# Moving a sum over partitions by one set of products, and the reciprocals that read it by one pair, in two MLPs

## The chip, the cores and the metric

The kernel runs on one core of a Trainium2 chip. The metric is the device time of one launch in microseconds (us); the time of a kernel is the median of its runs.

## The reference

One inference step through two layers of a hybrid decoder, for a prompt of 512 positions and 8 samples of one position each, all in float32. Layer 0 mixes dilated-window attention and gated linear attention, layer 1 is a Mamba-2 mixer. After each mixer stands an MLP, and the two MLPs are what the change touches:

```python
def rms_norm(x, w):
    y = x * lax.rsqrt(jnp.mean(x * x, axis=-1, keepdims=True) + EPS)
    return y * w

def sq_relu_mlp(h, w_up, w_down):
    u = jnp.maximum(h @ w_up, 0)
    return (u * u) @ w_down

h = h + sq_relu_mlp(rms_norm(h, norm_mlp), w_up, w_down)     # D_MODEL 1024, D_FF 4096
```

The factor of `rms_norm` is one number per position. Squared ReLU takes that factor out as its square, so the MLP can run on `h * w` without the factor, and what comes down is multiplied by 1 / (mean(h*h) + EPS): a reciprocal and no root.

## The kernel before

Activations lie with features on the 128 partitions and the 520 positions (512 + 8) in the free dimension, cut in two halves of 260 (`LO`). `h` holds 8 blocks of 128 features, `hn` the same blocks times the norm's weights. Weights come from memory in units of 512 KB into `ring`, 8 slots; SyncE issues the load of a slot when TensorE has counted the unit in it as done (`units_multiplied`).

Each MLP runs in two chunks (`c` = 0, 1) of 2048 hidden features: 8 steps of the up-projection (`f` = 0 to 7, a pair of units each), then 4 of the down-projection (`j`, two pairs of units each). A step is what `quad` issues (L944): seven products in place of eight block products, in the order 1, 6, 5, 7, 2, 3, 4 (a Strassen scheme of Winograd's form). "Set f" below is the seven products of up-step f of chunk 0, "pair f" the work of VectorE (`up(c, f)`) and ScalarE on it. Each of the products of an up-step is 4 matmuls of 128x128 by 128x260, which the trace shows as 8. They go to five accumulator banks: products 1 and 2 to bank 4, 6 to bank 5, 3 and 5 to bank 6, 7 to bank 7, 4 to bank 0. VectorE adds the banks into `u2`, `u3` and the four quarters of `hid`, ScalarE makes them `relu` and squared, and VectorE forms from them the sums that the down-projection wants (`pair_hid`, one pair later). In the middle of each pair VectorE also forms the weight sums of two steps on (`sum_weights`, four instructions of 128x512). All engines follow a program order written out by hand; semaphores join them. `may_start` (L909) holds the waits of TensorE ahead of each product, which ask for the read of the bank's last content.

Beside this the norm's factor is made in chunk 0. After pair f (f < `SQUARES_IN` = 4) ScalarE squares two blocks of `h` into `hsq` (`squared_late`, L1160), behind its work on the pair's last quarter, and VectorE adds them to `rstd` (`add_square`, L1481), behind its own last instruction of the pair. When all 8 are added, TensorE sums them over the partitions by two matmuls with a matrix of ones into banks 1 and 2, which nothing else in the MLP uses (`norm`, L554, called at L961, source line L558 in the trace); it waits there for `squares_added`. VectorE then makes `std`, the reciprocal of mean plus EPS, in two halves, and sets `rstd` to zero (L1853 to L1858). The first reader of `std` is the first step of the down-projection; `rstd` is next used in chunk 1.

The lines around the change on TensorE and on VectorE:

```python
quad(n + f, (w + f,), up_operand, pairs if c == 0 and f == 0 else None)
if c == 0 and f == SQUARES_IN - 1:
    norm(r, SUMS)
```
```python
if c == 0 and f == SQUARES_IN:
    for i, (cols, _) in enumerate(MATMULS):
        dve.wait_ge(norm_summed, 2 * r + i + 1)
```

Of the kernel before, what the change touches and what calls it, by code (L numbers as in the profile page):

```python
# [90 lines left out]
SQUARES_IN = 4  # L91
# [53 lines left out]
def build(nc, A):  # L145
    ctx = ExitStack()
    with ctx:
        sems = {}

        def sem(name):  # L150
            if name not in sems:
                sems[name] = ctx.enter_context(nc.semaphore(name))
            return sems[name]
# [4 lines left out]
        def flat(ap):  # L158

            names = "abcd"[:len(ap.shape) - 1]  # L160
            return ap.rearrange(f"p {' '.join(names)} -> p ({' '.join(names)})")
# [106 lines left out]
        c = ExitStack()  # L268
# [72 lines left out]
        def loads(base, w, m):  # L341
            u = 2 * w + m
            return 16 * (base[u % RING] + u // RING + 1)
# [4 lines left out]
        def turns_before(n):  # L348

            return n // 2  # L350
# [180 lines left out]
        def _(pe):  # L531
# [22 lines left out]
            def norm(r, banks=B[4:6]):  # L554

                pe.wait_ge(squares_added, (r + 1) * DC)
                for bank, (cols, _) in zip(banks, MATMULS):
                    mm(bank[:, 0:cols.stop - cols.start], ones, rstd[:, cols], start=True, stop=True).then_inc(  # L558
                        norm_summed, 1)
# [340 lines left out]
            def mlp(layer, r, base, t_before):  # L900

                def weight(m, w, q):

                    s, (even, odd) = w % WSLOTS, (2 * q, 2 * q + 1)
                    return {1: ring[:, 2 * s, even], 2: ring[:, 2 * s, odd], 3: ssum[:, s, 2, q],
                            4: ring[:, 2 * s + 1, odd], 5: ssum[:, s, 0, q], 6: ssum[:, s, 1, q],
                            7: ring[:, 2 * s + 1, even]}[m]

                def may_start(m, n):  # L909

                    if m == 2:
                        pe.wait_ge(sem("p1_copied"), n + 1)
                    elif m == 3:
                        pe.wait_ge(sem("banks_read"), 5 * n + READ["c22"])
                    elif m == 1 and n:
                        pe.wait_ge(sem("c11_read"), n)
                    elif n:
                        pe.wait_ge(sem("banks_read"), 5 * n - 5 + READ[{6: "u2", 5: "c12", 7: "u3", 4: "c21"}[m]])
                    if m == 4 and n == layer * QUADS:
                        for t in (t_before - 2, t_before - 1):  # L920
                            pe.wait_ge(copied[t % 2], turns_before(t) + 1)

                def product(m, n, ws, operand, pairs, ready=None):

                    bank = {1: XB, 2: XB, 3: ZB, 4: VB, 5: ZB, 6: YB, 7: WB}[m]
                    every = len(ws) * (DC // 2)
                    if pairs[0] == 0:
                        may_start(m, n)
                    for q in pairs:
                        w = ws[q // (DC // 2)]  # L930
                        if ready is not None:
                            pe.wait_ge(*ready(q))
                        if m in (1, 2, 4):
                            pe.wait_ge(ring_in[2 * (w % WSLOTS) + (m == 4)], loads(base, w, m == 4))
                        else:
                            pe.wait_ge(sem("weights_summed"), layer * CHUNKS * WQ + w + 1)
                        x = mm(bank[:, 0:LO], weight(m, w, q % (DC // 2)), operand(m, q),  # L937
                               start=q == 0 and m not in (2, 3), stop=q == every - 1, skip_group_check=True)
                    if pairs[-1] == every - 1 and m != ORDER[-1]:
                        x.then_inc(sem("products"), 1)  # L940
                    return x

                def quad(n, ws, operand, first=None):

                    every = range(len(ws) * (DC // 2))
                    left = every
                    if first is not None:
                        for m in (1, 6, 5, 7):
                            product(m, n, ws, operand, every[:-1], first)
                        left = every[-1:]  # L950
                    for m in ORDER:
                        x = product(m, n, ws, operand, left if m in (1, 6, 5, 7) else every, first)
                    x.then_inc(units_multiplied, 2 * len(ws))

                for c in range(CHUNKS):
                    n, w = layer * QUADS + c * (FQ + DQ), c * WQ
                    for f in range(FQ):
                        pairs = lambda q: (sem("hn_paired"), layer * (DC // 2) + q + 1)
                        quad(n + f, (w + f,), up_operand, pairs if c == 0 and f == 0 else None)
                        if c == 0 and f == SQUARES_IN - 1:  # L960
                            norm(r, SUMS)  # L961
                    pairs = lambda q: (sem("hid_paired"), (layer * CHUNKS + c) * FQ + q + 1)
                    for j in range(DQ):
                        ws = [w + FQ + KW * j + i for i in range(KW)]
                        quad(n + FQ + j, ws, down_operand, pairs if j == 0 else None)

            mlp(0, 1, BASE0, T_DT)

            norm(2)
# [160 lines left out]
            for j in range(AHEAD, DC):  # L1130
                n = T_OUT1 + AHEAD + j
                bank_free(n)
                for part in range(CI // D):
# [3 lines left out]
                    unit(w, n, s, load + (2 * j + part) // RING + 1, yout, first=part * DC, start=part == 0,  # L1137
                         last=part == 1)
            mlp(1, 3, BASE1, T_END)
            norm(4)  # L1140

# [333 lines left out]
        def _(dve):  # L1475
# [5 lines left out]
            def add_square(r, k, late=False):  # L1481

                dve.wait_ge(squares, k + (r * DC + 1))
                if not (r == 0 and isinstance(k, int) and k == 0):
                    dve.wait_ge(squares_added, k + r * DC)
                V.tensor_tensor(rstd[:], rstd[:], hsq[:, k % 2] if late else hn[:, k], ALU.add).then_inc(  # L1486
                    squares_added, 1)
# [283 lines left out]
            def pair_hid(f, total):  # L1771

                dve.wait_ge(sem("hid_squared"), 4 * total)
                do(V.tensor_tensor(hid[:, f, 3:5], hid[:, f, 1:3], hid[:, f, 0:2], ALU.subtract))
                do(V.tensor_tensor(hid[:, f, 1], hid[:, f, 2], hid[:, f, 3], ALU.subtract))
                do(V.tensor_tensor(hid[:, f, 6], hid[:, f, 1], hid[:, f, 5], ALU.subtract), "hid_paired")

            def mlp(layer, r, base):
# [25 lines left out]
                def up(c, f):  # L1804

                    n, w = layer * QUADS + c * (FQ + DQ) + f, c * WQ + f
                    sums(n)
                    if f:
                        pair_hid(f - 1, (layer * CHUNKS + c) * FQ + f)
                    nothing = lambda: None  # L1810
                    outs(n, w + 1, hid[:, f, 2], hid[:, f, 1], hid[:, f, 5], lambda: sum_weights(base, w + 2), nothing,
                         nothing)
# [34 lines left out]
                for c in range(CHUNKS):  # L1847
                    for f in range(FQ):
                        up(c, f)
                        if c == 0 and f < SQUARES_IN:  # L1850
                            add_square(r, 2 * f, True)
                            add_square(r, 2 * f + 1, True)
                        if c == 0 and f == SQUARES_IN:  # L1853
                            for i, (cols, _) in enumerate(MATMULS):
                                dve.wait_ge(norm_summed, 2 * r + i + 1)
                                do(V.tensor_scalar(std[:, cols], B[1 + i][:, 0:LO], 1.0 / D, EPS, ALU.mult, ALU.add))
                                do(V.reciprocal(std[:, cols], std[:, cols]))
                            do(V.memset(rstd[:], 0.0))  # L1858
                    pair_hid(FQ - 1, (layer * CHUNKS + c + 1) * FQ)
                    for j in range(DQ):  # L1860
                        down(c, j)
# [43 lines left out]
            dve.wait_ge(hn_ready, HN_BEFORE[1] + DC)  # L1905
            pair_hn(DC // 2 - 1)
            mlp(0, 1, BASE0)


# [10 lines left out]
            f = lambda i: flat(dtmp[:, i])  # L1920
# [228 lines left out]
            dve.wait_ge(hn_ready, HN_BEFORE[3] + DC)  # L2149
            pair_hn(DC // 2 - 1)  # L2150
            mlp(1, 3, BASE1)
            dve.wait_ge(hn_ready, HN_BEFORE[4] + DC)
            for cols, _ in MATMULS:
# [153 lines left out]
```

## Time and profile before

| | before |
|---|---|
| median of 3 runs | 1839.95 us (1839.89, 1839.95, 1843.37) |
| profiled execution, whole | 1841.68 us |
| profiled execution, span from first to last instruction | 1839.8 us |
| mean granted TensorE clock | 0.975 of full speed |
| TensorE busy with matmuls | 1759.2 us (96%) |
| VectorE busy | 1013.6 us (55%) |
| ScalarE busy | 399.8 us (22%) |

The profiled execution's 1841.68 us is its span and 1.9 us around it. Engines are named PE (TensorE matmuls), PEld (its weight loads), DVE (VectorE), ACT (ScalarE), POOL (GpSimd) and SP (SyncE). L558 is line 558 of the kernel. In the trace a source line can be that of a helper: L937 is every matmul of the two MLPs.

### The profile page before, as it was taken

To read this page: it belongs to the slowest core of one execution; us is meant where nothing else is said; L and a number is where in the kernel's file an instruction comes from. 1 tells how busy PE (TensorE), PEld (TensorE's weight loads), DVE (VectorE), ACT (ScalarE), POOL (GpSimd) and SP (SyncE) were. 2 spreads that over 40 slices of the span, in tenths; PEclk is the share of its full clock that TensorE was granted. 3 is DMA by queue.
4 is the path that set the end of the run, shared out by engine and by line. 5 is a ranking of instruction groups with operands and counts; after the bars stand their busy time and mean duration, and the time that the engine had idled before them with its cause. 6 is when DMAs were issued, how large, how long until landed. Compare 5 with 4: busy or idle time off the path is not lost.

```text
span 1839.8 us, 22734 instructions
## 1 busy us (share of the span) xinstructions
PE 1759.2 (96%) x8378; PEld 1473.5 (80%) x8378; DVE 1013.6 (55%) x1877; ACT 399.8 (22%) x980; POOL 129.4 (7%) x205
## 2 busy tenths in 40 slices
PE   6999999899999999999999999999999999999994
PEld 5776747777788888887888888888888788888884
DVE  4443773546554354545577878777632564355453
ACT  2322002113310032001333244432211320022100
POOL 1000210000000000000110111110100000000001
PEclk9999998889999999997999999999999999999997
DMA  7211531015546756441343333433222333443211
GB/s 269 69 58 47 175 128 47 25 48 194 211 155 228 282 198 252 174 168 36 128 152 129 140 114 128 151 142 133 98 103 92 137 115 115 160 161 137 112 49 47
DMA packets 50246, 244.23 MB, mean 133 GB/s; under 512 B 7624, under 2 KB 10776, under 8 KB 45040
## 3 DMA queue, kind: packets, MB, share of 16 engines
q1 hardware_dynamic: 37392, 123.75, 19.8%
q0 software_dynamic: 12624, 119.21, 16.9%
q8 instruction: 59, 0.97, 0.2%
q14 instruction: 27, 0.22, 0.0%
q10 hardware_dynamic: 144, 0.09, 0.0%
HBM read 227.56 MB, written 82.53 MB: 169 GB/s over the span
## 4 chain that ended last, share of the span: by engine, by line
PE 92%; DVE 4%; ACT 1%; DMA 1%; issue 1%; DVEq 0%; POOL 0%; ACTq 0%; SPq 0%
PE bank L937 42%; PE bank L543 34%; PE bank L1104 2%; PE bank L1026 1%; PE bank L645 1%; PE bank L629 1%; PE bank L1010 1%; PE bank L1031 1%; PE bank L688 1%; DMA ring<-units 1%; PE bank L779 1%; DVE rstd L1486 1%; PE bank L1040 1%; PE bank L1074 0%; PE bank L989 0%
## 5 line engine op out<-in xcount | busy, mean ns | idle before, releaser
L543 PE MATMUL bank<-hn,ring 128*128 128x260 f32 x2304 | 550.3, 393 | 5.5 <-DVE hn L1505 4.5
L543 PEld LDWEIGHTS bank<-hn,ring 128*128 128x128 f32 x2304 | 434.4, 194 | 78.3 <-issue 15.1
L937 PE MATMUL bank<-hid,ring 128*128 128x260 f32 x1024 | 231.0, 382 | 0.0
L937 PEld LDWEIGHTS bank<-hid,ring 128*128 128x128 f32 x1024 | 194.6, 190 | 29.9
L937 PE MATMUL bank<-hid,ssum 128*128 128x260 f32 x768 | 174.2, 382 | 0.0
L937 PEld LDWEIGHTS bank<-hid,ssum 128*128 128x128 f32 x768 | 145.9, 190 | 22.4
L937 PE MATMUL bank<-hn,ring 128*128 128x260 f32 x512 | 124.9, 386 | 1.8 <-DVE hnt L1769 1.8
L937 PE MATMUL bank<-hnt,ring 128*128 128x260 f32 x512 | 123.0, 382 | 0.0
L937 PE MATMUL bank<-hnt,ssum 128*128 128x260 f32 x512 | 118.2, 383 | 1.7 <-DVE hid L1798 1.7
L1789 DVE TENSOR_TENSOR u<-bank,p1c 128x260 f32<-128x260 f32 x48 | 20.6, 429 | 172.8 <-PE bank L937 170.8
L937 PEld LDWEIGHTS bank<-hn,ring 128*128 128x128 f32 x512 | 98.1, 192 | 17.5 <-DVE hnt L1769 2.2
L937 PEld LDWEIGHTS bank<-hnt,ssum 128*128 128x128 f32 x512 | 97.5, 191 | 17.1 <-DVE hid L1798 2.1
L937 PEld LDWEIGHTS bank<-hnt,ring 128*128 128x128 f32 x512 | 97.3, 190 | 14.9
L1311 ACT ACTIVATE hid<-hid 128x260 f32<-128x260 f32 x96 | 40.5, 421 | 253.8 <-DVE hid L1795 175.3
L1794 DVE TENSOR_TENSOR u<-bank,u 128x260 f32<-128x260 f32 x48 | 20.6, 429 | 122.5 <-PE bank L937 122.4
L1956 DVE SCALAR_TENSOR_TENSOR conv<-xe,pg,conv 128x512 f32<-128x512 f32 x96 | 72.2, 752 | 3.4
L1323 ACT ACTIVATE p1c<-bank 128x260 f32<-128x260 f32 x48 | 18.5, 385 | 249.1 <-PE bank L937 249.1
L543 PE MATMUL bank<-mixT,ring 128*128 128x260 f32 x224 | 58.6, 423 | 5.7 <-DVE h L1741 5.6
L937 PE MATMUL bank<-hn,ssum 128*128 128x260 f32 x256 | 61.5, 383 | 0.2
L543 PEld LDWEIGHTS bank<-mixT,ring 128*128 128x128 f32 x224 | 46.6, 212 | 18.7 <-DVE h L1741 7.4
L1755 DVE TENSOR_TENSOR ssum<-ring 128x512 f32<-128x512 f32 x64 | 44.3, 692 | 28.4 <-DMA ring<-units 26.4
L543 PE MATMUL bank<-yout,ring 128*128 128x260 f32 x256 | 56.3, 382 | 0.0
(352 smaller groups left out, 2125.8 us busy)
## 6 DMA issues: line engine op xcount, KB each, us to landing
ring<-units SPq DMA_DIRECT2D x224, 512.0 KB, 4.3
seg<-cums POOLq DMA_DIRECT2D x8, 1024.0 KB, 4.8
ss<-ssm POOLq DMA_DIRECT2D x8, 1024.0 KB, 7.6
xb<-sxs POOLq DMA_DIRECT2D x8, 1024.0 KB, 4.9
out_ssm<-ss POOLq DMA_DIRECT2D x8, 1024.0 KB, 5.9
out_win_k<-cache_k POOLq DMA_DIRECT2D x8, 1022.0 KB, 8.9
out_win_v<-cache_v POOLq DMA_DIRECT2D x8, 1022.0 KB, 6.6
gath<-cache_k POOLq DMA_DIRECT2D x12, 256.0 KB, 5.2
```

The costliest lines, as they stand in the source:

```text
L543: x = mm(half(n), ring[:, s, k], src[:, first + k, cols], start=start and k == blocks[0], stop=last and k == blocks[-1])
L629: mm(B[4 + j][:, 0:(j + 1) * P], qr[rows, j * P:(j + 1) * P], kr[rows, 0:(j + 1) * P], start=True, stop=True).then_inc(sem("scored"), 1)
L645: mm(B[7][AD * e:AD * e + AD, kt * P:TP], vtok[:, kt, AD * e:AD * e + AD], pt[:, PT_AT[kt]:PT_AT[kt] + TP - kt * P], start=kt == 0, stop=k ...
L688: x = mm(B[5][rows, :], spt[:, i, b, :], slot[n % SLOTS][:, i], start=False, stop=b % (NB // 2) == NB // 2 - 1 and i == NBR - 1, skip_grou ...
L937: x = mm(bank[:, 0:LO], weight(m, w, q % (DC // 2)), operand(m, q), start=q == 0 and m not in (2, 3), stop=q == every - 1, skip_group_chec ...
L1104: x = mm(bank(n), ring[:, w, k], yout[:, part * DC + k, cols], start=part == 0 and k == 0, stop=part == 1 and k == DC - 3, skip_group_chec ...
L1311: ins = run(out, src, ACT.Relu)
L1323: run(p1c[:], B[4][:, 0:LO], ACT.Copy).then_inc(sem("p1_copied"), 1)
L1755: first = tick(V.tensor_tensor(ssum[:, s, 0], a21, a22, ALU.add), "vec_step")
L1789: do(V.tensor_tensor(u2[:], B[5][:, 0:LO], p1c[:], ALU.add), "banks_read")
L1794: do(V.tensor_tensor(u3[:], B[7][:, 0:LO], u2[:], ALU.add), "banks_read")
L1956: cdo(V.scalar_tensor_tensor(out, xe[:, j, tap:tap + TP], pg[:, d, 4 * j + tap:4 * j + tap + 1], out, ALU.mult, ALU.add), "taps_done" if t ...
```

## The change

TensorE's sum over the partitions is issued after set 4 of the products where it was issued after set 3, and VectorE's two additions of EPS, two reciprocals and one memset after pair 5 where they were after pair 4. Nothing is added or removed; the squares themselves and their additions to `rstd` stay where they are. It holds in both MLPs.

```diff
@@ TensorE, mlp
                         quad(n + f, (w + f,), up_operand, pairs if c == 0 and f == 0 else None)
-                        if c == 0 and f == SQUARES_IN - 1:
+                        if c == 0 and f == SQUARES_IN:
                             norm(r, SUMS)
@@ VectorE, mlp
                         if c == 0 and f < SQUARES_IN:
                             add_square(r, 2 * f, True)
                             add_square(r, 2 * f + 1, True)
-                        if c == 0 and f == SQUARES_IN:
+                        if c == 0 and f == SQUARES_IN + 1:
                             for i, (cols, _) in enumerate(MATMULS):
                                 dve.wait_ge(norm_summed, 2 * r + i + 1)
                                 do(V.tensor_scalar(std[:, cols], B[1 + i][:, 0:LO], 1.0 / D, EPS, ALU.mult, ALU.add))
```

## Rows read from the trace of the kernel before

**Rows 1.** The page: busy time by engine; shares of the chain that ended last.
```profile
PE 1759.2 (96%) x8378; PEld 1473.5 (80%) x8378; DVE 1013.6 (55%) x1877; ACT 399.8 (22%) x980; POOL 129.4 (7%) x205
...
PE 92%; DVE 4%; ACT 1%; DMA 1%; issue 1%; DVEq 0%; POOL 0%; ACTq 0%; SPq 0%
```

**Rows 2.** Waits of TensorE in the whole span: us in total, times, longest.
```profile
PE bank L558 <- DVE rstd L1486: 25.7, 5, 12.0
...
PE bank L937 <- DVE hid L1798: 1.7, 1, 1.7
```

**Rows 3.** Timeline of TensorE, layer 0, then 1: start, us; idle before, releaser.
```profile
460.71 1.92 PE L937 MATMUL bank<-hn,ring 128*128 128x260 f32 x8
...
476.76 1.14 PE L558 MATMUL bank<-rstd,normc 128*128 128x260 f32 x4 [3.61 <-DVE rstd L1486]
477.74 1.92 PE L937 MATMUL bank<-hn,ring 128*128 128x260 f32 x8
...
1467.24 1.14 PE L558 MATMUL bank<-rstd,normc 128*128 128x260 f32 x4 [3.61 <-DVE rstd L1486]
1468.22 3.53 PE L937 MATMUL bank<-hn,ring 128*128 128x260 f32 x8
```

**Rows 4.** Windows by set: length; busy (instructions) by engine; TensorE clock, DMA share, GB/s.
```profile
448.44:460.71 12.27, 12.27 (x57) 10.64 (x56) 7.60 (x14) 4.55 (x11) 0.49 (x1) 1.00 0.47 171
...
472.98:477.74 4.76, 1.15 (x5) 0.87 (x5) 1.82 (x3) 1.90 (x4) 0.97 (x2) 1.00 0.91 330
477.74:490.02 12.28, 12.28 (x58) 10.64 (x57) 5.77 (x11) 2.77 (x7) 0.00 (x0) 1.00 0.31 129
490.02:502.65 12.63, 12.54 (x58) 10.55 (x57) 11.10 (x17) 3.38 (x9) 0.49 (x1) 1.00 0.46 168
502.65:514.92 12.27, 12.27 (x57) 10.64 (x56) 6.20 (x12) 3.85 (x10) 0.97 (x2) 1.00 0.66 256
...
1463.47:1468.22 4.75, 1.14 (x5) 0.87 (x5) 1.82 (x3) 1.90 (x4) 0.00 (x0) 1.00 0.65 221
1468.22:1482.18 13.96, 13.96 (x57) 11.79 (x56) 5.77 (x11) 2.77 (x7) 0.00 (x0) 0.88 0.01 1
1482.18:1494.81 12.63, 12.54 (x57) 10.56 (x56) 11.10 (x17) 3.37 (x9) 0.49 (x1) 1.00 0.44 166
```

**Rows 5.** Windows inside layer 1's set 4, same columns.
```profile
1468.22:1471.54 3.32, 3.32 (x9) 2.55 (x8) 0.00 (x0) 0.00 (x0) 0.00 (x0) 0.52 0.00 0
1471.54:1475.17 3.63, 3.63 (x17) 3.16 (x16) 1.41 (x3) 0.39 (x1) 0.00 (x0) 0.97 0.00 0
```

**Rows 6.** Timeline of VectorE, layer 0, pairs 1 and 3.
```profile
450.66 1.51 DVE L1486 TENSOR_TENSOR rstd<-rstd,hsq 128x520 f32<-128x520 f32 x2 [1.52 <-ACT hsq L1164]
452.22 0.43 DVE L1789 TENSOR_TENSOR u<-bank,p1c 128x260 f32<-128x260 f32 x1
...
473.26 0.42 DVE L1801 TENSOR_TENSOR hid<-u,bank 128x260 f32<-128x260 f32 x1 [1.37 <-PE bank L937]
475.20 1.50 DVE L1486 TENSOR_TENSOR rstd<-rstd,hsq 128x520 f32<-128x520 f32 x2 [1.52 <-ACT hsq L1164]
```

**Rows 7.** Timeline of VectorE, layer 0, from the end of pair 4.
```profile
490.29 0.42 DVE L1801 TENSOR_TENSOR hid<-u,bank 128x260 f32<-128x260 f32 x1 [1.37 <-PE bank L937]
490.75 0.43 DVE L1856 TENSOR_SCALAR std<-bank 128x260 f32<-128x260 f32 x1
491.21 1.78 DVE L1857 RECIPROCAL std<-std 128x260 f32<-128x260 f32 x1
...
495.44 0.49 DVE L1858 MEMSET rstd<- 128x520 f32 x1 [0.18 <-PE bank L937]
...
498.55 0.43 DVE L1795 TENSOR_TENSOR hid<-bank,u 128x260 f32<-128x260 f32 x1
...
506.45 0.43 DVE L1789 TENSOR_TENSOR u<-bank,p1c 128x260 f32<-128x260 f32 x1 [3.11 <-PE bank L937]
```

**Rows 8.** Timeline of TensorE, layer 0, product 3 of set 5.
```profile
499.04 2.02 PE L937 MATMUL bank<-hn,ssum 128*128 128x260 f32 x8
```

**Rows 9.** Instructions that write or read the tile std: durations in ns, first and last start.
```profile
L1824 DVE TENSOR_TENSOR cq<-cq,std x48: 428/430/431, 542.4 to 1814.6; 128x260 f32<-128x260 f32 x48
```

**Rows 10.** The chain that ended last, layer 0, first step of chunk 1.
```profile
626.28 0.03 issue
626.31 13.58 DMA ring<-units
...
643.03 17.14 PE bank L937 x77
```

## The prediction

> **What bounds the kernel now.** The page first: TensorE is busy 96% of the span, and the chain of work that ended last lies on it for 92% [rows 1]. So a change is worth what it takes from, or adds to, TensorE's own idle time and its slow stretches; VectorE at 55% matters only where TensorE waits for it. Next the list of TensorE's waits. The largest is L558, the sum of squares over the partitions, waiting for L1486, the addition of squares on VectorE: 25.7 us in five waits [rows 2]. Five is once per norm, and the change touches two of the five, those inside the MLPs. The timeline of TensorE gives these two their size: 3.61 us of idle time in each MLP, ahead of L558 at 476.76 and at 1467.24 [rows 3]. The reader should see that this is no shortage of anything: the products of set 4 stand ready behind L558, held up only because TensorE's program order puts the sum ahead of them.
>
> Why is it late? TensorE reaches L558 right at the end of set 3. Only then can VectorE read the last bank (473.26), ScalarE square that quarter and then the last two blocks of `h`, and VectorE add them (475.20 and 1.50 us on) [rows 6]. This tail follows every one of the pairs 0 to 3, but after pairs 0 to 2 nobody waits for it. Last come the windows by set, which is where the terms are read: a set that nothing disturbs takes 12.27 us with TensorE busy all of it [rows 4].
>
> **The wait for the squares, layer 0.** Set 3 starts at 460.71, set 4 at 477.74: 17.03 us, of which 12.27 us is the set [rows 3, 4]. The other 4.76 us is its own window, with TensorE busy 1.15 us [rows 4]. In it the sum itself, from its start to that of set 4, takes 477.74 - 476.76 = 0.98 us [rows 3]. The sum stays, one set later, so the gain is 4.76 - 0.98 = 3.78 us. At its new place it asks for additions that ended at 475.20 + 1.50 = 476.70 [rows 6]; the end of set 4 without the wait is 472.98 + 12.27 = 485.25, so 8.5 us of cover. The cover would have to go altogether before it cost anything.
>
> Does set 4 run without a wait when it starts 4.76 us earlier? It then stands to VectorE and ScalarE as sets 1 to 3 do today, with a pair's additions behind its start. In set 2 these begin at 450.66, 2.22 us in, and `u2` follows at 452.22; TensorE is busy 12.27 of 12.27 us [rows 4, 6]. So additions at that place cost TensorE nothing. Term: 0, taken from that row.
>
> The sum's 0.98 us now comes behind a running pipeline, where its four matmuls might take no more than the share of a set, 4/56 x 12.27 = 0.88 us [rows 4]. That would gain another 0.1 us per MLP; I keep 0.98.
>
> **Layer 1.** The same window is 4.75 us and the sum 1468.22 - 1467.24 = 0.98 us, so 3.77 us [rows 3, 4]. Here something is added: set 4 takes 13.96 us in place of 12.28, at a granted clock of 0.88 [rows 4]. The first product takes 3.32 us at 0.52 of full speed, so nearly all of it at the 1.2 GHz level, and the next three are back at 2.4 GHz but for 3% [rows 5]. What TensorE did before the fall was to stand idle for 3.61 us and sum for 0.98 us. With the idle time gone nothing is left to lower the clock, as the sets of these rows that follow another directly show 1.00 [rows 4]. Gain: 13.96 - 12.28 = 1.68 us.
>
> Layer 0's equal wait cost no clock: its set 4 has 1.00 and 12.28 us [rows 4]. The Trainium skill (TensorE: Matmul & The Clock Gate, "Part 1: The HAM clock gate") says that an idle TensorE is put back to half clock, and that where the change lands differs from run to run of one kernel. The trace agrees as far as one of two equal waits was followed by the low clock; if both were, this page would add one more such loss to what is won, and if neither, take one away.
>
> **VectorE's reciprocals.** They move from the head of set 5 to that of set 6. From 490.75 to the memset's end at 495.44 + 0.49 = 495.93 VectorE is taken for 5.18 us [rows 7]. Queued behind it is `u2` of that set, then `pair_hid`, `u3` and the quarter whose read product 3 wants: L1795 ends at 498.98, and product 3 starts at 499.04, late [rows 7, 8]. The set takes 12.63 us, 0.36 us more than an undisturbed one, in both MLPs alike [rows 4]. After the change set 6 has the same work, and VectorE comes to it from pair 5, a pair without additions, as today it comes to set 5 from pair 4. So 0.36 us goes from set 5 and comes back in set 6: term 0. No row shows the reciprocals in set 6, so bounds: from -0.36 us, if VectorE comes early, to +1.5 us per MLP, if it were as late as after additions of 1.50 us [rows 6]. The row of set 5 is nearest.
>
> VectorE's wait for the sum is met long before. The sum would end near 485.25 + 1.1 us, and VectorE asks at the end of pair 5, a set later. Does the work still fit before the down-projection? In set 6 VectorE would be busy 11.1 of 12.63 us, in set 7 6.2 of 12.27, as in sets 5 and 6 now; already 506.45 finds it waiting 3.11 us for TensorE [rows 4, 7]. `std` is first read at 542.4 [rows 9], less the gain 538.6; it would be ready near 472.98 + 12.27 + 0.98 + 12.27 + 5.9 = 504.4. The moved instructions issue no DMA, and ScalarE, GpSimd and SyncE have none of them, so no queue is passed.
>
> **What runs with TensorE.** SyncE's loads and GpSimd's cache copies are issued on TensorE's count of units, so they move forward with it. One transfer shows on the chain: 13.58 us from 626.31, after which TensorE, having waited 1.7 us, goes on at 643.03 [rows 2, 10]. It was issued by TensorE's own progress, so it moves too: term 0. Were it fixed in time instead, layer 0's 3.78 us would be lost there.
>
> **The sum.** 3.78 + 3.77 + 1.68 = 9.23 us from the profiled execution's own 1841.68 us: 1832.45. The median of the runs is 1.73 us below the profiled execution, the size of one loss of clock (1.68 us), and the three runs with the profiled one stand at 1839.9, 1841.7 and 1843.4, steps of about that size. I estimate from this that the median run lost no clock in either MLP; then it gains 3.78 + 3.77 = 7.55: 1839.95 - 7.55 = 1832.40. Both ways give 1832.4, which is the forecast.
>
> **The rivals.**
> *The clock falls otherwise.* If the median run of before held one loss as the profile did, it gains 9.23: 1830.7; if it held two, 10.9: 1829.0. If the runs after lose clock once elsewhere, 1834.1. For: the runs of one kernel differ by 3.5 us. Against: 1839.9 came twice and looks like a floor.
> *The late set takes more.* The reciprocals cost 1.5 us more in each MLP: 1832.4 + 3.0 = 1835.4. For: no row has them in set 6. Against: the rows of set 5 in both layers, 12.63 us each.
> *The load of chunk 1 takes layer 0's part back:* 1832.4 + 3.8 = 1836.2. For: the 13.58 us is the one transfer on the chain in the MLPs. Against: it starts with TensorE's own count.
> *Slower: VectorE late at the hand-over.* The work now stands one set nearer to the down-projection, which waits for pair 7's sums. If none of the 5.18 us were caught up in sets 6 and 7, TensorE would wait that long in each MLP: 1832.4 + 10.4 = 1842.8. It decides from the point at which VectorE has less than 5.2 us free in the two sets. The rows give 1.5 + 6.1 us.
> *The change does nothing:* the wait has another cause than the squares, and TensorE stands as long after set 4: 1839.95. Against it is the releaser named in both MLPs [rows 3].
>
> **How the numbers follow.** Forecast 0.57, clock 0.25, late set 0.07, load 0.06, slower 0.02, nothing 0.03. About 0.2%, 3.7 us, is what a measurement of this kernel tells from no change, so faster means below 1836.3. Forecast, clock and late set are faster, the load's case stands on the border and is halved: 0.57 + 0.25 + 0.07 + 0.03 = 0.92. Same: 0.03 + 0.03 = 0.06. Slower: 0.02. The range takes in the clock's cases and most of the late set: 1829.0 to 1835.2, with some 0.85 inside.
>
> **What would show it.** In the changed kernel TensorE's waits name L558 three times, not five, for some 18.5 us. Set 4 follows set 3 after 12.3 us in both MLPs; L558 starts with no idle time ahead after set 4, and set 5 follows after 0.9 to 1.0 us at clock 1.00. Set 6 takes about 12.6 us, set 5 12.3. Wrong would be idle time at L558's new place, a set 6 above 13 us, or a first step of the down-projection that waits for `pair_hid`.

## The result, and the profile after

The changed kernel takes 1830.53 us, the median of 6 runs (1829.86 to 1835.14), against 1843.43 us of 6 runs of the kernel before (the three known ahead of the prediction and three more: 1844.57, 1846.64 and 1843.49). The medians lie 12.9 us apart; the ratio is 0.9937, with an interval of 0.9921 to 0.9954, which is faster by some 11.6 us. A second series gave 0.9943 (0.9923 to 0.9963). Two of all the runs below, one of e4 (4693.51 us) and one of e10 (2095.86 us), were disturbed far beyond all others and are in no figure here. The profiled execution takes 1832.44 us in place of 1841.68, 9.24 us less.

The page of the profile after: span, and busy time of the engines, which answers to [rows 1].

```profile
span 1830.5 us, 22734 instructions
...
PE 1755.9 (96%) x8378; PEld 1470.8 (80%) x8378; DVE 1013.5 (55%) x1877; ACT 398.5 (22%) x980; POOL 129.3 (7%) x205
```

The waits of TensorE (us in total, times, longest), to be read beside [rows 2]:

```profile
PE bank L558 <- DVE rstd L1486: 19.0, 3, 12.6
...
PE bank L937 <- DVE hid L1798: 2.4, 1, 2.4
```

Two of the five waits at L558 are gone; the three that stay belong to the other norms. The sum is 6.7 us less and not 2 x 3.61 = 7.2, because the longest of the three, at the start of the launch, took 12.6 us this time in place of 12.0. The second line is the wait behind the loads of chunk 1 in layer 0, which has grown from 1.7 to 2.4 us.

The timeline of TensorE around the sum, layer 0, then layer 1 (compare [rows 3]):

```profile
473.20 1.92 PE L937 MATMUL bank<-hn,ring 128*128 128x260 f32 x8
...
483.72 1.92 PE L937 MATMUL bank<-hnt,ring 128*128 128x260 f32 x8
485.47 1.04 PE L558 MATMUL bank<-rstd,normc 128*128 128x260 f32 x4
486.35 1.92 PE L937 MATMUL bank<-hn,ring 128*128 128x260 f32 x8
...
1472.59 1.04 PE L558 MATMUL bank<-rstd,normc 128*128 128x260 f32 x4
1473.47 1.92 PE L937 MATMUL bank<-hn,ring 128*128 128x260 f32 x8
```

No bracket stands behind L558: TensorE goes from set 4 into the sum and on into set 5, and the sum takes 0.88 us. The windows by set (length; busy and instructions by engine; granted clock of TensorE, DMA share, GB/s), layer 0's set 4, sum, sets 5, 6 and 7, then layer 1's set 4 and sum, which answer to [rows 4]:

```profile
473.20:485.47 12.27, 12.27 (x57) 10.64 (x56) 7.59 (x14) 4.54 (x11) 0.97 (x2) 1.00 0.67 258
485.47:486.35 0.88, 0.88 (x6) 0.76 (x5) 0.43 (x1) 0.15 (x1) 0.42 (x1) 1.00 0.00 0
486.35:498.62 12.27, 12.27 (x57) 10.64 (x56) 5.77 (x11) 3.45 (x9) 0.06 (x1) 1.00 0.43 171
498.62:511.25 12.63, 12.54 (x58) 10.56 (x57) 11.10 (x17) 3.38 (x9) 0.97 (x2) 1.00 0.65 251
511.25:523.52 12.27, 12.27 (x58) 10.64 (x57) 6.19 (x12) 3.83 (x10) 0.49 (x1) 1.00 0.46 172
1460.32:1472.59 12.27, 12.27 (x58) 10.64 (x56) 7.59 (x14) 4.54 (x11) 0.00 (x0) 1.00 0.25 87
1472.59:1473.47 0.88, 0.88 (x6) 0.76 (x5) 0.43 (x1) 0.15 (x1) 0.42 (x1) 1.00 0.00 0
```

Set 4 takes 12.27 us in both MLPs at full clock, the 12.63 us of the set in which VectorE comes late has moved from set 5 to set 6, and set 7 is undisturbed.

Where the 9.3 us between the two spans went, taken from the starts of the first product of each MLP and of the sum behind it (424.67, 826.94, 1414.38 and 1817.46 us before; 424.88, 823.93, 1411.22 and 1808.74 after): layer 0's MLP is 3.22 us shorter, layer 1's 5.56, the mixer between them 0.15 and the tail 0.58 shorter; the part ahead of layer 0's MLP is 0.21 us longer. Layer 0's 3.22 is the wait's 3.88 us (4.76 - 0.88) less the 0.7 us by which the wait for the loads grew. Layer 1's 5.56 is 3.87 us of wait and 1.68 us of low clock.

### The profile page after: what moved, and what is told of

Same layout as the page of the kernel before. It is cut to its first block, busy times and chain, and to the rows that moved or that the text cites. A ratio compares the mean times of both kernels' runs of the same rounds, so it can differ in the third digit from the quotient of the medians.

```text
span 1830.5 us, 22734 instructions
## 1 busy us (share of the span) xinstructions
PE 1755.9 (96%) x8378; PEld 1470.8 (80%) x8378; DVE 1013.5 (55%) x1877; ACT 398.5 (22%) x980; POOL 129.3 (7%) x205
## 4 chain that ended last, share of the span: by engine, by line
PE 92%; DVE 4%; DMA 1%; ACT 1%; issue 1%; DVEq 0%; POOL 0%; ACTq 0%; SPq 0%
PE bank L937 42%; PE bank L543 34%; PE bank L1104 2%; PE bank L1026 1%; PE bank L645 1%; PE bank L629 1%; PE bank L1010 1%; PE bank L688 1%; PE bank L1031 1%; DMA ring<-units 1%; PE bank L779 1%; PE bank L1040 1%; PE bank L1074 0%; PE bank L989 0%; DVE rstd L1486 0%
```

## The experiments

The theory: TensorE's wait for the last squares is the gain, 3.78 us in each MLP, with the low clock that may follow it; where the reciprocals stand counts for no more than 0.36 us. Its rivals: the reciprocals' place is the gain; the sum's place in TensorE's order matters in itself; the rest of the gain is clock lost anywhere. Each kernel was timed in five rounds beside the kernel before, on the same chip. The numbers e0 to e10 are the labels of the runs.

**The kernel before again (e0).** No edit.

> The kernel before once more, to see how often the wait at the sum costs clock. Theory (each of the two waits of 3.61 us is followed by a low clock of some 1.7 us in some runs and in others not): times on steps of about 1.7 us between 1840 and 1847, and a mean clock that falls as the time rises; in the trace the waits are 3.61 us in both MLPs, and set 4 takes either 12.3 or 14.0 us. Rival (the spread comes from elsewhere, a transfer or the other waits): set 4 takes the same in every trace.

Its 12 runs lie between 1838.54 and 1848.13 us, ratio 1.0004 (0.9991 to 1.0017). The trace shows the low clock in both MLPs this time. TensorE, layer 0 and layer 1, with the windows of layer 0's sum and set 4 behind them:

```profile
474.94 2.10 PE L558 MATMUL bank<-rstd,normc 128*128 128x260 f32 x4 [3.61 <-DVE rstd L1486]
476.83 3.67 PE L937 MATMUL bank<-hn,ring 128*128 128x260 f32 x8
...
1466.86 1.60 PE L558 MATMUL bank<-rstd,normc 128*128 128x260 f32 x4 [3.61 <-DVE rstd L1486]
1468.25 3.19 PE L937 MATMUL bank<-hn,ring 128*128 128x260 f32 x8
```
```profile
474.94:476.83 1.89, 1.89 (x4) 1.49 (x5) 0.00 (x0) 0.00 (x0) 0.00 (x0) 0.50 0.53 223
...
476.83:491.14 14.31, 14.31 (x57) 12.03 (x56) 5.77 (x11) 2.76 (x7) 0.00 (x0) 0.86 0.21 86
```

The wait is 3.61 us in every trace in which sum and squares stand as before (before, e0, e2), but what follows differs: here the sum itself already runs at 0.50 of full speed, the 1.2 GHz level, and the loss is (1.89 - 0.98) + (14.31 - 12.27) = 2.95 us in layer 0. In layer 1 it is (1.39 - 0.98) + (13.55 - 12.28) = 1.68 us. So the expected sizes of 12.3 or 14.0 us for set 4 were too neat, and the expected steps of 1.7 us are not there: the 71 times of the kernel before in the three series of these runs fill the stretch from 1838.5 to 1850.0 us, and below the two slowest no two neighbours are more than 0.8 us apart.

**The sum alone (e1).**

```diff
-                        if c == 0 and f == SQUARES_IN - 1:
+                        if c == 0 and f == SQUARES_IN:
                             norm(r, SUMS)
```

> Only TensorE's half: the sum over the partitions after set 4, the reciprocals after pair 4 as before. Theory (the gain is TensorE's wait for the squares and the clock that follows it): the whole gain of the change, at least 7.5 us by the waits and 9 to 12 with the clock; VectorE finds the sum just made when it asks, and set 5 starts 0.9 us later than without the sum, so product 3 of set 5 should not wait and set 5 should take 12.27, not 12.63 us. Rival (the gain comes from the reciprocals' new place): no more than 1 us of gain. Rival (VectorE then waits for the sum and holds up set 5): half the gain or less, set 5 above 14 us.

Median 1830.21 us, ratio 0.9924 (0.9908 to 0.9941): the whole gain. The windows of the sum and of sets 5 and 6, layer 0:

```profile
487.69:488.57 0.88, 0.88 (x6) 0.76 (x4) 0.57 (x2) 0.15 (x1) 0.42 (x1) 1.00 0.00 0
488.57:500.84 12.27, 12.27 (x57) 10.66 (x56) 10.52 (x16) 3.45 (x9) 0.06 (x1) 1.00 0.46 172
500.84:513.11 12.27, 12.27 (x57) 10.66 (x56) 6.19 (x12) 3.60 (x9) 0.96 (x2) 1.00 0.67 258
```

VectorE does its reciprocals at the head of set 5 (it starts on the first half at 488.42), and set 5 takes 12.27 us all the same. The sum, now between sets 4 and 5, puts off set 5 by 0.88 us, more than the 0.36 us by which VectorE came late. So the second half of the change isn't needed, and in the trace the first half alone is 0.36 us per MLP better than both; the times can't tell so small a difference.

**The reciprocals alone (e2).**

```diff
-                        if c == 0 and f == SQUARES_IN:
+                        if c == 0 and f == SQUARES_IN + 1:
                             for i, (cols, _) in enumerate(MATMULS):
```

> Only VectorE's half: the reciprocals after pair 5, the sum after set 3 as before. Theory: the time of the kernel before within 0.2%; TensorE waits 3.61 us at the sum in both MLPs, set 5 takes 12.27 and set 6 12.63 us. Rival (the reciprocals' place is the gain): 7 to 9 us faster.

Ratio 1.0001 (0.9986 to 1.0017): nothing. TensorE at the sum in layer 0, then the windows of sets 5 and 6:

```profile
477.26 2.10 PE L558 MATMUL bank<-rstd,normc 128*128 128x260 f32 x4 [3.61 <-DVE rstd L1486]
```
```profile
493.14:505.42 12.28, 12.28 (x58) 10.66 (x57) 6.19 (x12) 3.60 (x9) 0.49 (x1) 1.00 0.46 172
505.42:518.04 12.62, 12.53 (x57) 10.57 (x56) 11.10 (x17) 3.36 (x9) 0.96 (x2) 1.00 0.65 250
```

Both waits of 3.61 us are there, set 5 takes 12.28 and set 6 12.62 us. The rival that puts the gain on the reciprocals falls.

**The squares early (e3).** Sum and reciprocals as before; three, three and two squares after pairs 0, 1 and 2, on ScalarE and VectorE alike.

```diff
+SQUARES_OF = {0: (0, 1, 2), 1: (3, 4, 5), 2: (6, 7)}
...
-                        if c == 0 and f < SQUARES_IN:
-                            add_square(r, 2 * f, True)
-                            add_square(r, 2 * f + 1, True)
+                        if c == 0:
+                            for k in SQUARES_OF.get(f, ()):
+                                add_square(r, k, True)
```

> Sum and reciprocals where they were before, but the eight squares and additions after pairs 0, 1 and 2, three, three and two of them, so that none is left behind pair 3. Theory (what counts is that the last addition is done when TensorE reaches the sum): no wait at the sum, set 4 at 12.27 us; the gain of the change less what a third addition costs in sets 1 and 2, where product 3 may start up to 0.6 us late: 7 to 11 us faster than before. Rival (the place of the sum in TensorE's order costs in itself): no gain.

Ratio 0.9936 (0.9918 to 0.9954), the gain of the change by another way, with the sum at its old place. Its sum and sets 4 and 5:

```profile
474.17:475.05 0.88, 0.88 (x6) 0.76 (x5) 0.42 (x1) 0.15 (x1) 0.42 (x1) 1.00 0.00 0
475.05:487.32 12.27, 12.27 (x57) 10.64 (x56) 5.77 (x11) 3.45 (x9) 0.54 (x2) 1.00 0.66 256
487.32:499.95 12.63, 12.54 (x58) 10.56 (x57) 11.10 (x17) 3.37 (x9) 0.49 (x1) 1.00 0.43 168
```

The third addition, for which up to 0.6 us was expected in sets 1 and 2, costs nothing there: the windows of the two are 12.27 and 12.28 us. What counts is that the additions are done when TensorE arrives.

**Half the standstill (e4).** The kernel before with the sum behind the first product of set 4.

```diff
                     for m in ORDER:
                         x = product(m, n, ws, operand, left if m in (1, 6, 5, 7) else every, first)
+                        if m == 1 and after1 is not None:
+                            after1()
...
-                        if c == 0 and f == SQUARES_IN - 1:
-                            norm(r, SUMS)
+                        quad(n + f, (w + f,), up_operand, pairs if c == 0 and f == 0 else None,
+                             (lambda: norm(r, SUMS)) if c == 0 and f == SQUARES_IN else None)
```

> The kernel before with the sum inside set 4, behind its first product, so that TensorE has 1.75 us of work before it waits for the squares: the wait should be about 1.9 us in place of 3.61 us in each MLP. Theory (the low clock comes from the length of the standstill, and the median run of before pays for it in both MLPs): no low clock after a wait of 1.9 us, so 3.5 us of gain from the waits and 3.4 to 4.6 us from the clock, 7 to 8 us in all. Rival (any standstill at this place lowers the clock): 3.5 us of gain, with set 4 at 13.5 to 14.3 us as in the kernel before.

Ratio 0.9974 (0.9959 to 0.9989), some 4.8 us faster: between the two. The timeline, layer 0 and layer 1:

```profile
476.88 1.14 PE L558 MATMUL bank<-rstd,normc 128*128 128x260 f32 x4 [1.86 <-DVE rstd L1487]
477.86 3.67 PE L937 MATMUL bank<-hnt,ssum 128*128 128x260 f32 x16
...
1464.38 1.48 PE L558 MATMUL bank<-rstd,normc 128*128 128x260 f32 x4 [1.86 <-DVE rstd L1487]
1465.66 5.06 PE L937 MATMUL bank<-hnt,ssum 128*128 128x260 f32 x16
```

Windows of layer 1's sum and of the seven products behind it:

```profile
1464.38:1465.66 1.28, 1.28 (x5) 1.02 (x6) 0.00 (x0) 0.00 (x0) 0.00 (x0) 0.76 0.53 218
...
1465.66:1479.32 13.66, 13.66 (x58) 11.59 (x57) 7.19 (x14) 3.21 (x8) 0.49 (x1) 0.90 0.04 5
```

The wait is 1.86 us as expected, but in layer 1 the low clock follows it none the less (5.06 us for two products that take 3.67 at full clock), in layer 0 not. The loss in layer 1 is (1.28 - 0.98) + (13.66 - 12.27) = 1.69 us. So a standstill half as long doesn't save the clock for certain, and the theory's expectation of 7 to 8 us failed. How often the clock falls here one trace can't say.

**No standstill, old neighbourhood (e8).** The same with the sum behind the second product (`m == 6`).

> The kernel before with the sum behind the first two products of set 4, 3.5 us further on than before and 8.8 us earlier than in the changed kernel. Theory (the standstill alone is what costs, time and clock, and not the place of the sum): a wait of about 0.1 us, full clock in set 4 of both MLPs, times and mean clock like those of the changed kernel within 2 us. Rival (the chip loses clock at this place by itself): set 4 again at 13.5 us or more in one of the MLPs, 2 to 4 us slower than the changed kernel.

Ratio 0.9948 (0.9927 to 0.9968), the changed kernel in the same rounds 0.9943. The second product and the sum, layer 0, then layer 1:

```profile
482.34 1.92 PE L937 MATMUL bank<-hnt,ssum 128*128 128x260 f32 x8
484.37 1.14 PE L558 MATMUL bank<-rstd,normc 128*128 128x260 f32 x4
...
1467.70 1.92 PE L937 MATMUL bank<-hnt,ssum 128*128 128x260 f32 x8
1469.72 1.15 PE L558 MATMUL bank<-rstd,normc 128*128 128x260 f32 x4
```

The sum starts 2.03 us behind the product's start, where the next product comes after 1.75 us, so TensorE loses about 0.3 us; the timeline lists no wait. The products around it run at full clock in both MLPs, and the place in itself costs nothing.

**The reciprocals at the hand-over (e5).** The changed kernel with the block of the reciprocals moved behind the last `pair_hid` of chunk 0.

```diff
                     pair_hid(FQ - 1, (layer * CHUNKS + c + 1) * FQ)
+                    if c == 0:
+                        for i, (cols, _) in enumerate(MATMULS):
+                            dve.wait_ge(norm_summed, 2 * r + i + 1)
...
```

> The changed kernel with the reciprocals put off further, behind the last sums of pair 7, where VectorE now waits 10.1 us for TensorE. Theory (VectorE's lateness at product 3 is all that the reciprocals cost, 0.36 us per MLP, and there is room at the hand-over): sets 5, 6 and 7 take 12.27 us each, no new wait, some 0.7 us less than the changed kernel, within the noise of the times. Rival (late at the hand-over): TensorE waits up to 5.2 us in the first step of the down-projection, up to 10 us more.

Ratio 0.9935 (0.9914 to 0.9956), not to be told from the changed kernel. Sets 6 and 7 take 12.27 us each, TensorE waits at none of these places, and VectorE still has time over before the first bank of the down-projection. VectorE there, in the kernel before, then in this one:

```profile
540.64 0.43 DVE L1789 TENSOR_TENSOR u<-bank,p1c 128x260 f32<-128x260 f32 x1 [10.11 <-PE bank L937]
```
```profile
535.78 0.49 DVE L1859 MEMSET rstd<- 128x520 f32 x1 [0.18 <-DVE std L1858]
541.17 0.43 DVE L1789 TENSOR_TENSOR u<-bank,p1c 128x260 f32<-128x260 f32 x1 [4.90 <-PE bank L937]
```

**The reciprocals twice (e6).** The changed kernel with the loop over `enumerate(MATMULS)` run two times.

> The changed kernel with the additions of EPS and the reciprocals computed twice over, 4.5 us more on VectorE at the head of set 6. Theory (the head of set 6 has no slack left: product 3 already waits 0.26 us for VectorE): product 3 waits some 4.7 us, set 6 takes about 17 us, and a standstill of that length lowers the clock too; 9 us slower than the changed kernel by the waits, 12 to 15 with the clock. Rival (VectorE's work at this place is hidden): within 1 us of the changed kernel. Second rival, the hand-over: a wait in the first step of the down-projection; the theory expects none.

Ratio 1.0014 (1.0000 to 1.0027) to the kernel before, so it gives back all of the gain. Product 3 of set 6, in the changed kernel (layer 0), then here in layers 0 and 1, and this run's window of set 6 in layer 0:

```profile
507.63 2.02 PE L937 MATMUL bank<-hn,ssum 128*128 128x260 f32 x8
```
```profile
513.52 3.84 PE L937 MATMUL bank<-hn,ssum 128*128 128x260 f32 x8 [4.64 <-DVE hid L1795]
...
1506.05 3.41 PE L937 MATMUL bank<-hn,ssum 128*128 128x260 f32 x8 [4.63 <-DVE hid L1795]
```
```profile
499.95:519.84 19.89, 15.25 (x58) 12.46 (x57) 15.60 (x21) 3.60 (x9) 0.97 (x2) 0.83 0.42 159
```

In the changed kernel product 3 starts some 0.25 us late; here it waits 4.64 us. So of the 4.5 us more on VectorE about 4.4 come out as waiting, and next to nothing is hidden at that place; the set after it is back at 12.27 us, and no wait shows at the hand-over. Set 6 takes 19.89 us in layer 0, more than the expected 17, since low clock adds 19.89 - 12.27 - 4.64 = 3.0 us.

**The cache copies later (e7, e10).** The kernel of e5, and all of GpSimd's cache copies from the end of layer 0's chunk 0 on wait for four more units.

```diff
-                cache_copy(U_UP0 + 5 * n // PIECES)
+                at = 5 * n // PIECES
+                cache_copy(U_UP0 + at + (4 if at > 28 else 0))
```

> The kernel with the reciprocals at the hand-over, and GpSimd's cache copies from the end of layer 0's chunk 0 on released four units later, so that none of them starts beside the loads that the first step of chunk 1 needs. Theory (those copies make the loads slow, 14 us where 4.3 us is the median, and TensorE waits 1.2 to 2.4 us for the weight sums): the loads land in 5 to 8 us, that wait of TensorE vanishes, 2 to 3 us less than the changed kernel. Rival (the loads are slow for another reason, or the copies only collide later): no gain, or a new wait further on, at the start of layer 1's mixer above all.

> The version with the reciprocals at the hand-over and the copies four units later, beside the changed kernel on one chip. Theory: 2 to 3 us less than the changed kernel, by 0.7 us in sets 5 and 6 and 1.2 to 2.5 us at the loads of chunk 1. Rival: no difference that shows in the times, with the same gain in the trace given back at another place.

Ratios 0.9916 (0.9897 to 0.9935) and 0.9924 (0.9898 to 0.9950), medians of 1829.06 and 1829.71 us. TensorE's wait for the weight sums of chunk 1 is gone from its list in both traces (1.6 us in e5). Loads issued around the start of chunk 1, first in the changed kernel (e5 has the same 11.2 us), then in e7 (e10 the same 5.0 us); KB, median us to landing:

```profile
ring<-units SPq DMA_DIRECT2D x8, 512.0 KB, 11.2
```
```profile
ring<-units SPq DMA_DIRECT2D x8, 512.0 KB, 5.0
```

This version is the fastest that was run. Its interval overlaps that of the changed kernel, so that it beats it rests on both series pointing the same way and on the two comparisons below.

**The changed kernel again (e9).** No edit.

> The changed kernel once more, in the same rounds as the other two. Theory: 11 to 13 us faster than before; in the trace no wait at the sum, full clock in sets 3 to 7 of both MLPs, and the wait for the loads of chunk 1 between 1.2 and 2.5 us. Rival (the first measurement caught slow runs of before): 7 to 9 us.

Ratio 0.9943 (0.9923 to 0.9963). No low clock in sets 3 to 7, the wait for the loads 1.5 us. Its own runs spread from 1829.88 to 1838.20 us.

**Time and clock taken apart.** Each run's time comes with the mean clock granted to TensorE in it, to three decimals. The 155 runs of all kernels for which it is listed are fitted by least squares with one slope and one offset for each kernel. The slope comes out as 1.83 us for each 0.001 of mean clock, beside 1.84 us for 0.001 of the span of 1840 us (the 6 runs of before in the first series have no clock listed):

| kernel | runs | mean us | mean clock | offset to before at equal clock |
|---|---|---|---|---|
| before | 71 | 1843.97 | 0.9740 | 0 |
| changed (first series, e9) | 13 | 1832.97 | 0.9759 | -7.6 |
| e1 sum alone | 6 | 1830.23 | 0.9770 | -8.3 |
| e2 reciprocals alone | 12 | 1843.78 | 0.9742 | +0.2 |
| e3 squares early | 6 | 1831.98 | 0.9765 | -7.5 |
| e4 half the standstill | 11 | 1839.35 | 0.9753 | -2.4 |
| e5 at the hand-over | 6 | 1833.18 | 0.9757 | -7.8 |
| e6 twice | 12 | 1847.08 | 0.9731 | +1.4 |
| e7, e10 copies later | 11 | 1829.65 | 0.9764 | -10.1 |
| e8 behind two products | 7 | 1834.99 | 0.9750 | -7.2 |

The 11.0 us between the means of the changed kernel and of before are 7.6 us at equal clock and 11.0 - 7.6 = 3.4 us of clock. The runs scatter by 1.0 us around the fit, which makes an offset uncertain by some 0.3 us (one standard error). The fit itself is a rougher tool than that: by its windows e4 waits 2 x 1.75 = 3.5 us less than before, and its offset shows 2.4.

**The two MLPs alone.** The traces give a second check, free of what happens outside the MLPs. Taken as above, from the first product to the sum behind the MLP, the two MLPs together take 805.4, 808.0 and 807.5 us in the three traces with the 3.61 us waits (before, e0, e2), 796.6 and 795.8 us in the two of the changed kernel. The means are 10.8 us apart. The others: e1 794.8, e3 795.2, e5 795.1, e8 796.6, e7 and e10 793.2 each, e4 801.7, e6 809.0 us. Outside, layer 0's first product starts anywhere from 422.8 (e0) to 432.3 us (e8), and at 424.9 and 429.0 in the two traces of the changed kernel, so that a single time says little.

## Why the prediction was right, and where not

**The waits.** Right. 3.78 + 3.77 = 7.55 us were worked out; the windows show 3.88 + 3.87 = 7.75 us, and the offset at equal clock is 7.6 us, give or take 0.3. That the squares are the cause is shown from three sides: e1 (only the sum moved), e3 (only the squares moved) and e8 (the sum moved no further than the squares need) all have the gain, e2 has none.

**The sum behind a running pipeline.** The 0.88 us that was kept as a lower bound is what it takes; 0.98 was 0.1 too much per MLP.

**The clock.** This is the term that was mis-sized. The mechanism was right: the low clock in set 4 goes with the standstill, and none of the eight traces without a standstill there shows a low clock anywhere in the two MLPs. But the prediction read steps of 1.7 us into four times and took 1839.9 us for a floor without loss, so its median gained nothing by clock. There are no such steps, and 1839.9 us is near the low end of what the kernel before does: its 71 runs lie between 1838.5 and 1850.0 us with a mean of 1844.0. Three traces with the 3.61 us wait lost 0, 2.95 and 2.63 us after it in layer 0 and 1.68, 1.68 and 1.68 us in layer 1, a mean of 3.5 us for both, which fits the 3.4 us of the table. The gain in a typical run is therefore 11 us. What stood as a rival, "the clock falls otherwise", is what happened to the kernel before; that the predicted 1832.4 us came near the 1830.5 (and 1834.6 in the second series) is in part luck: the gain was put too low, and so was the median of three from which it was counted. Counted from the profiled execution, whose own loss was in the sum, the forecast was 9.23 us and the difference 9.24. That they meet so closely is luck too: layer 0 gave 3.22 us in place of 3.78, layer 1 5.56 in place of 5.45, and the stretches outside the MLPs 0.5 in place of nothing.

**The reciprocals.** Right as a sum, 0.36 us moved from set 5 to set 6. Not seen was that they needn't move: e1 shows that the moved sum gives VectorE the time it lacked. That there was room for the work was right, but the slower rival, VectorE late at the hand-over, was priced too high. TensorE starts the down-projection without a wait, and VectorE waits 10.1 us there for its first bank: e5 puts all 5.2 us at that point and pays nothing. The bound "as late as after additions" had no occasion either; e6 shows what more work there costs, nearly one for one.

**What runs with TensorE.** The load at chunk 1 moved forward with TensorE, as said, but its wait isn't fixed: 1.7 us before, 2.4 after, 1.2 to 1.6 in e1, e2, e5 and e9. Its cause is shown by e7 and e10: the copies issued beside the loads. At equal clock they gain 10.1 - 7.8 = 2.3 us over e5; in the traces 1.9 us, all of it in layer 0's MLP.

**Open.** Why the low clock follows one standstill and not its equal, in one run and not in the next, isn't settled; e4 shows it even behind 1.86 us. Nor why the changed kernel still spreads over 8 us: its traces have low clock only outside the MLPs, and the stretch ahead of layer 0's MLP is 4.1 us longer in the one than in the other. No run here changes those stretches.

## What to carry to other kernels

An instruction that waits for the slow tail of a side calculation blocks everything behind it on its engine; put it behind enough other work that the tail has ended, and look whether its reader still has time. One move can make the other needless, so try the halves. And when a standstill of TensorE goes, count its clock as well as its length: take both from several traces, since a single one shows one throw of the dice.

## What the runs showed of the hardware

The same standstill of 3.61 us was followed by a loss of clock of 0, 1.7, 2.6 or 3.0 us, beginning with the sum's own matmuls in some traces and behind them in others; after 1.86 us it was 0 in layer 0 and 1.7 in layer 1, and after 4.6 us (e6) 3.0 and 1.7 us. The Trainium skill (TensorE: Matmul & The Clock Gate, "Part 1: The HAM clock gate") says that an idle TensorE goes back to half clock, and that the point at which its clock changes varies from run to run. The traces agree: where the clock fell, the granted clock behind the wait is 0.50 (e0, the sum) or 0.52 of full speed (before, the first product), the 1.2 GHz level, and equal waits differ.

Loads of 512 KB that land in 5.0 us (e7, e10) took 11.2 us (median of eight, changed kernel) beside three copies that GpSimd issues at one moment. And VectorE's reciprocal of 128x260 takes 1.78 us where its addition of EPS of the same shape takes 0.43 [rows 7], so the two reciprocals are 3.6 of the 5.18 us.
